# Weight-block sums moved from VectorE to GpSimd and one tile later, and two chunks' second statistics moved behind the transposes

**Profiler page.** How to read it: one execution, slowest core, us unless ns; L and a number is a source line. 1 busy time by engine, 2 the same in 40 slices (tenths; PEclk the granted TensorE clock), 3 DMA queues, 4 the chain that set the end, 5 groups by cost and what they waited for, 6 DMA issues and landing times.

```text
span 2520.8 us, 40868 instructions; the slowest of 8 cores (2511.2 to 2520.8 us)
## 1 busy us (share of the span) xinstructions
PE 2386.9 (95%) x11724; PEld 1105.0 (44%) x11724; DVE 2116.6 (84%) x3439; ACT 1157.7 (46%) x1768; POOL 1614.4 (64%) x1136
## 2 busy tenths in 40 slices
PE   8899986997999999999999999999999999999898
PEld 3345432442444444444444444444444444444363
DVE  5877776889898989989898999989898998989813
ACT  3552451460553626354462635355373635446270
POOL 5763283293693957678494867759495766949560
PEclk9999987998999999999999999999999999999999
DMA  9889499597677677766677776667767676665652
GB/s 177 185 153 207 165 231 265 194 274 257 202 238 238 201 267 219 252 200 240 227 225 257 224 270 212 242 213 232 247 217 268 218 248 201 240 231 200 243 176 102
DMA packets 92939, 558.25 MB, mean 221 GB/s; under 512 B 12433, under 2 KB 14737, under 8 KB 34353
## 3 DMA queue, kind: packets, MB, share of 16 engines
q1 hardware_dynamic: 75490, 478.99, 55.9%
q0 software_dynamic: 17232, 76.65, 14.7%
HBM read 536.51 MB, written 64.21 MB: 238 GB/s over the span
## 4 chain that ended last, share of the span: by engine, by line
PE 68%; DVE 13%; issue 7%; DMA 6%; POOL 3%; ACT 2%; DVEq 0%; SPq 0%; ACTq 0%; POOLq 0%
PE bank L475 30%; PE bank L536 20%; PE bank L344 7%; PE bank L493 4%; DMA sb_tmp<-wscr 4%; DVE sb_xrt L1239 3%; PE bank L438 2%; DMA wscr<-sb_tmp 2%; DVE sb_stat L1245 2%; DVE sb_stat L1393 1%; DVE sb_vext L1075 1%; PE bank L453 1%; DVE sb_stat L1258 1%; PE bank L575 1%; POOL sb_xrt L1769 1%
## 5 line engine op out<-in xcount | busy, mean ns | idle before, releaser
L1097 DVE SCALAR_TENSOR_TENSOR bank<-sb_vext,sb_params,bank 128x512 f32<-128x512 f32 x1740 | 1152.9, 751 | 0.0
L475 PE MATMUL bank<-sb_hT,sb_wring 128*128 128x512 bf16 x3904 | 850.2, 380 | 11.8 <-DMA sb_wring<-wscr 10.8
L475 PEld LDWEIGHTS bank<-sb_hT,sb_wring 128*128 128x128 bf16 x3904 | 382.4, 98 | 474.5 <-issue 18.1
L536 PE MATMUL bank<-sb_wring,sb_rb 128*128 128x512 bf16 x2496 | 552.2, 382 | 20.4 <-DVE sb_xrt L1364 8.0
L900 ACT ACTIVATE sb_rtmp<-bank 128x512 f32<-128x512 f32 (+1 forms) x525 | 308.0, 587 | 219.9 <-PE bank L475 216.1
L536 PEld LDWEIGHTS bank<-sb_wring,sb_rb 128*128 128x128 bf16 x2496 | 245.7, 98 | 320.7 <-issue 30.9
L910 ACT ACTIVATE sb_rb<-sb_rtmp 128x512 bf16<-128x512 f32 (+1 forms) x524 | 326.0, 622 | 49.6 <-ACT sb_rtmp L900 1.9
L344 PE MATMUL bank<-sb_xT,sb_wring 128*128 128x512 bf16 x1440 | 336.6, 390 | 0.0
L1765 POOL TENSOR_TENSOR sb_xrt<-sb_xrt,sb_hT 128x512 f32<-128x512 f32 x26 | 33.0, 1269 | 339.6 <-DVE sb_hT L1377 339.6
L790 ACT ACTIVATE sb_tmp<-sb_acc 128x512 f32<-128x512 f32 x64 | 38.3, 624 | 440.3 <-DVE sb_acc L1106 380.8
L438 PE MATMUL bank<-sb_wring,sb_mix 128*128 128x512 bf16 x1024 | 226.7, 382 | 0.5 <-ACT sb_mix L858 0.3
(11 more groups left out here) (190 smaller groups left out, 2785.3 us busy)
## 6 DMA issues: line engine op xcount, KB each, us to landing
sb_wring<-wscr SPq DMA_DIRECT2D x383, 1024.0 KB, 6.4
sb_xrt<-xp SPq DMA_DIRECT2D x64, 512.0 KB, 11.8
yp<-sb_xrt POOLq DMA_DIRECT2D x60, 512.0 KB, 3.7
sb_wring<-wblk POOLq DMA_DIRECT2D x21, 1024.0 KB, 17.9
wscr<-sb_wring SPq DMA_DIRECT2D x18, 1024.0 KB, 14.9
sb_xT<-xpt POOLq DMA_DIRECT2D x15, 1024.0 KB, 16.0
sb_xrt<-wblk POOLq DMA_DIRECT2D x4, 1024.0 KB, 15.6
sb_tmp<-wscr SPq DMA_DIRECT2D x4, 1024.0 KB, 21.3
```

What stands on the lines that cost most here:

```text
L475: mm = pe.e.matmul(out, w[:, k, i * 128:(i + 1) * 128], HT(t)[:, k, 0:T], start=k == 0, stop=k == 7)
L536: mm = pe.e.matmul(o[:], a, w[:, k, :], start=frees is not None and q + k == 0, stop=q == 1 and k == 7, skip_group_check=frees is None)
L1097: dve.e.scalar_tensor_tensor(out=o[:], in0=src, scalar=wk, in1=o[:], op0=ALU.mult, op1=ALU.add).then_inc(s_tap.h, s_tap.tick((t, c, k)))
```

**Old kernel.**

| | before |
|---|---|
| median of 3 runs | 2590.87 us (2525.7 to 2870.58) |
| the profiled execution | 2521.87 us, span 2520.8 us |
| spans of the 8 cores | 2511.2 to 2520.8 us |
| mean granted TensorE clock | 0.974 to 0.979 |
| busy, TensorE / VectorE | 2386.9 us (95%) / 2116.6 us (84%) |
| busy, GpSimd / ScalarE | 1614.4 us (64%) / 1157.7 us (46%) |
| DMA | 558.25 MB, mean 221 GB/s |

**Computes.**

```python
def trunk_layer(x, hist_pool, hist_conv, pos0, ...):
    z = x @ w_in + b_in                       # (B, L, 512 + 2*512)
    u, a, g = z[..., :512], z[..., 512:1024], z[..., 1024:]
    v = a * sigmoid(g)                        # GLU
    mix = concat([pool_mixer(u_ext), conv_mixer(v_ext)])
    # pool_mixer: windowed mean (2/4/8/16) minus the token, a 128x128 map, a scale
    # conv_mixer: causal depthwise conv (31 taps), LayerNorm over channels, silu
    h = layer_norm(ALPHA * x + mix @ w_out + b_out, ln1_g, ln1_b)
    f = square(relu(h @ w_up)) @ w_down       # hidden width 4096
    y = layer_norm(ALPHA * h + f, ln2_g, ln2_b)
    return y, u_ext[:, -15:], v_ext[:, -30:]
```

**Patch.** The seven-product form now holds for tiles 4 to 14 (it was 2 to 14), and the sums of weight blocks are made in tiles 2 and 3 (they were made in tiles 1 and 2). GpSimd makes them, two half-width sets of four sums per tile, and writes them out by its own DMA queue; VectorE makes none. Each half has four buffers of its own (`HOMES`), borrowed from tiles that are idle then, so a set is loaded at once. In the tiles after a seven-product tile (5 to 14) the second statistics of chunks 2 and 3, with their norm on ScalarE and their output rows on GpSimd, come later: VectorE makes them after the transposed rows are written, ScalarE within the up projection, GpSimd between its windows. The two small operations for the negative mean change their form.

```diff
-W0 = 2
-WSUM = {1: 0, 2: 1}
+W0 = 4
+WSUM = {2: 0, 3: 1}
...
+        HOMES = (("M0", "R0", "R1", "M1"), ("H0", "L", "H1", "P"))
+        WSRC, WDST = (13, 17, 19, 15), (21, 25, 27, 23)
...
+        POSTC = (2, 3)
+        POST_ACT = {5: 2, 8: 3}
+        X_AT = (5, 6, 9, 10)
+        POST = lambda i: 0 < i < last and wino(i - 1)
...
 # act_prep(t, 0): tmp free again
-                    act.wait_ge(s_ts["M"], (t - 1, 1))
+                    act.wait_ge(s_ts["M0"], t - 1)
+                    act.wait_ge(s_ts["M1"], t - 1)
...
 # act_program, tile i
-                        act_ynorm(i - 1, c)
+                        if not (POST(i) and c in POSTC):
+                            act_ynorm(i - 1, c)
...
+                    if POST(i) and mc in POST_ACT:
+                        act_ynorm(i - 1, POST_ACT[mc])
...
 # dve_program, tile i
-                if i > 0 and wino(i - 1):
+                if POST(i):
+                    for r in range(2):
+                        dve_last_cols(i - 1, r)
+                        dve_bn2(i - 1, 1, r)
+                        dve_var2(i - 1, r)
...
+                    dve_nmean2(i - 1, 0)
+                    dve_nmean2(i - 1, 1)
+                elif i > 0 and wino(i - 1):
...
+                if POST(i):
+                    for c in POSTC:
+                        dve_bn2(i - 1, 0, c)
+                        dve_bn2(i - 1, 1, c)
+                        dve_var2(i - 1, c)
                 step(taps, 10)
+                if POST(i):
+                    for c in POSTC:
+                        dve_nmean2(i - 1, c)
...
-                if i in WSUM:
-                    step(taps, 20)
-                    dve_wsum_a(i)
-                    step(taps, 22)
-                    dve_wsum_b(i)
-                    step(taps, 52)
-                else:
-                    step(taps, 94)
+                step(taps, 94)
...
+        def pool_wsum(t, n):
+            a, b, c, d = (home[k] for k in HOMES[n])
+            steps = ((a, b, a, (0, 1)), (b, c, b, (2,)), (c, c, a, ()), (d, d, c, (3,)))
+            for m, (o, x, y, needs) in enumerate(steps):
+                for j in needs:
+                    pool.wait_ge(s_tl[HOMES[n][j]], t)
+                if m >= 2:
+                    pool.wait_ge(s_tc, (t, n, (0, 2)[m - 2]))
+                pool.e.tensor_tensor(out=o, in0=x, in1=y, op=ALU.subtract).then_inc(s_tc.h, s_tc.tick((t, n, m)))
+                if m:
+                    pool_wsum_out(t, n, m - 1)
+            pool_wsum_out(t, n, 3)
+        def pool_wsum_out(t, n, m):
+            k = HOMES[n][m]
+            pool.wait_ge(s_tc, (t, n, m))
+            pool.e.dma_start(out=wscr[WDST[m] + WSUM[t]][:, n * 2048:n * 2048 + 2048]..., in_=home[k]).then_inc(...)
...
 # pool_program, tile i, behind pool_h(i, c) and ahead of pool_x1(nx, c)
+                if i in WSUM:
+                    pool_wsum(i, 0)
+                    pool_wsum(i, 1)
...
+        def sp_wsum_in(t, n):
+            if n == 0:
+                sp.wait_ge(s_wo, (t, 1, 3))
+                sp.wait_ge(s_mixc, (t, 3))
+                sp.wait_ge(s_v, (t + 1, 3))
+            else:
+                sp.wait_ge(s_a2, (t, 3))
+                sp.wait_ge(s_up, (t, 31))
+                sp.wait_ge(s_d, (t + 1, 3))
+            for k, b in zip(HOMES[n], WSRC):
+                sp_scratch_done(b + WSUM[t])
+                sp.e.dma_start(out=home[k], in_=wscr[b + WSUM[t]][:, n * 2048:n * 2048 + 2048]...).then_inc(...)
...
 # sp_program, between the reloads of tile i
-                    if i in WSUM and 4 <= k < 11:
-                        if k == 4:
-                            sp_wsum_in(i)
-                        elif k == 7:
-                            sp_wsum_out(i)
-                        elif k == 8:
-                            sp_wsum_in2(i)
-                        elif k == 10:
-                            sp_wsum_out2(i)
...
+                    if i in WSUM and k in (8, 12):
+                        sp_wsum_in(i, k // 12)
+                    if nx and wino(i - 1) and k in X_AT:
+                        sp_x(nx, X_AT.index(k))
+                    elif nx and not wino(i - 1) and 4 <= k < 8:
                         sp_x(nx, k - 4)
```

More of the change, by code:

```diff
@@ L174, in emit @@
         mix = sb("mix", [128, 8, TT], BF16)
-        ptmp = [sb(f"ptmp{i}", [128, PH + TT]) for i in range(2)]
+        ptmpb = sb("ptmp", [128, 2, PH + TT])
+        ptmp = [ptmpb[:, i, :] for i in range(2)]
         fixb = sb("fixb", [128, 16])
@@ L209, in emit @@
               acc[:].rearrange("p a n -> p (a n)").bitcast(BF16)[:, 2048:4096].rearrange("p (a n) -> p a n", a=8)]
-        wsR = [a.rearrange("p a n -> p (a n)") for a in s3][::-1]
+        two = lambda a: a.rearrange("p (a n) -> p a n", a=2)
         wsM = tmpb[:].rearrange("p a n -> p (a n)").bitcast(BF16)
-        wsL = lnb[:].bitcast(BF16)
+        wsH = hT[:].rearrange("p a n -> p (a n)")
+        home = {"M0": two(wsM[:, 0:2048]), "M1": two(wsM[:, 2048:4096]),
+                "R0": two(s3[1].rearrange("p a n -> p (a n)")), "R1": two(s3[0].rearrange("p a n -> p (a n)")),
+                "H0": two(wsH[:, 0:2048]), "H1": two(wsH[:, 2048:4096]), "L": two(lnb[:].bitcast(BF16)[:, 0:2048]),
+                "P": ptmpb[:].bitcast(BF16)[:, :, 0:1024]}
+        HOMES = (("M0", "R0", "R1", "M1"), ("H0", "L", "H1", "P"))
+        WSRC, WDST = (13, 17, 19, 15), (21, 25, 27, 23)
         hTf = hT[:].rearrange("p a n -> p (a n)").bitcast(F32)
@@ L250, in emit @@
         s_dg, s_pa = ev("diag"), ev("tap_sum")
-        s_tl = {k: ev("w_sums_in_" + k, 16) for k in ("R0", "R1", "M", "L")}
-        s_ts = {k: ev("w_sums_out_" + k, 16) for k in ("R0", "R1", "M", "L")}
+        s_tl = {k: ev("w_sums_in_" + k, 16) for k in HOMES[0] + HOMES[1]}
+        s_ts = {k: ev("w_sums_out_" + k, 16) for k in HOMES[0] + HOMES[1]}
         s_tc = ev("w_sums")
@@ L835, in act_mean_sq @@
                 act.wait_ge(s_lnA, ln_before(t))
+            if not smp(t) and t - 1 in WSUM:
+                act.wait_ge(s_ts["L"], t - 1)
             act.wait_ge(s_st, t)
@@ L876, in act_hT @@
             T = TW(t)
+            if not smp(t) and t - 1 in WSUM:
+                act.wait_ge(s_ts["H0"], t - 1)
+                act.wait_ge(s_ts["H1"], t - 1)
             if before(t) is not None and wino(t - 1):
@@ L1184, in dve_sum_step @@
             dve.wait_ge(*conv_of(t, c))
-            if not smp(t) and t - 1 in WSUM:
-                dve.wait_ge(s_ts["L"], t - 1)
             if c == 1:
@@ L1257, in dve_nmean1 @@
             dve.wait_ge(s_rs1, (t, c))
-            dve.e.scalar_tensor_tensor(out=s[0:n, 16:17], in0=s[0:n, 12:13], scalar=-1.0, in1=s[0:n, 15:16], op0=ALU.mult,
-                                       op1=ALU.mult).then_inc(s_m1.h, s_m1.tick((t, c)))
+            dve.e.tensor_scalar(out=s[0:n, 16:17], in0=s[0:n, 12:13], scalar1=s[0:n, 15:16], scalar2=-1.0, op0=ALU.mult,
+                                op1=ALU.mult).then_inc(s_m1.h, s_m1.tick((t, c)))
         def dve_hT_half(t, p, half):
@@ L1289, in dve_hT @@
             T = TW(t)
+            if not smp(t) and t - 1 in WSUM:
+                dve.wait_ge(s_ts["H0"], t - 1)
+                dve.wait_ge(s_ts["H1"], t - 1)
             if before(t) is not None and wino(t - 1):
@@ L1307, in dve_y1 @@
                                 op=ALU.add).then_inc(s_y1.h, s_y1.tick((t, h, c)))
[L1309 to L1331, removed]
         def dve_first_cols(t, r):
@@ L1405, in dve_nmean2 @@
             dve.wait_ge(s_rs2, (t, c))
-            dve.e.scalar_tensor_tensor(out=s[0:n, 16:17], in0=s[0:n, 12:13], scalar=-1.0, in1=s[0:n, 15:16], op0=ALU.mult,
-                                       op1=ALU.mult).then_inc(s_m2.h, s_m2.tick((t, c)))
+            dve.e.tensor_scalar(out=s[0:n, 16:17], in0=s[0:n, 12:13], scalar1=s[0:n, 15:16], scalar2=-1.0, op0=ALU.mult,
+                                op1=ALU.mult).then_inc(s_m2.h, s_m2.tick((t, c)))
         def dve_program():
@@ L1437, in dve_program @@
                 taps = dve_taps(nx) if nx else iter(())
-                if i > 0 and wino(i - 1):
+                if POST(i):
[3 more added lines that the diff above has]
+                        dve_var2(i - 1, r)
+                    for c in (2, 3):
+                        if c not in POSTC:
+                            dve_bn2(i - 1, 0, c)
[4 more added lines that the diff above has]
+                elif i > 0 and wino(i - 1):
                     for r in range(2):
@@ L1460, in dve_program @@
                     dve_glu(nx, 0)
+                    if POST(i) and 2 not in POSTC:
+                        dve_nmean2(i - 1, 2)
                     dve_glu(nx, 1)
@@ L1662, in pool_window @@
             L, u, d = PH + T, U(t)[:, g, :], MIX(t)[:, g, :]
+            if t - 2 in WSUM:
+                pool.wait_ge(s_ts["P"], t - 2)
             if t == 0:
@@ L1746, in pool_hidden @@
             if k == 3:
-                if t in WSUM:
-                    pool.wait_ge(s_ts["R0"], t)
```

(28 more changed lines are left out.)

**Forecast.** The prediction took TensorE to bound the kernel, losing time where something reaches it late. From 2521.9 us it took 40 for the first tiles and 18 for the start of tiles 5 to 14: 2464 us, between 2438 and 2500.

**After the run.** Change in run time: +0.44%.

The changed kernel took 2539.76 us (median of 20 runs, 2523.31 at the lowest), the kernel before 2525.36 us beside it. The ratio is 1.0044, 95% interval 1.0024 to 1.0064: a little slower, where 2464 us was forecast. In some executions of either kernel the cores of one die ran at a lower granted clock and took up to 2870.58 us; the ratio is of the others. The profiled execution took 2523.31 us, its span 2522.3 us, against 2521.87 and 2520.8 us; it is the fastest of the 20 runs, so differences between profiled executions come out some 16 us smaller than those between medians. Nearly equal times hide two large opposite moves. This is the windows view of the changed kernel, from transposes to transposes of tiles 1, 2, 3 and then 6; its columns are those of the earlier trace rows.

A forecast was written before the change was run, and what follows sets the result against it.

The forecast's parts named there:

- The first tiles, with the weight sums moved to GpSimd: Tiles 1 to 3: sums off VectorE, blocking stores off the reload queue; 158, 155 and 155 us, 40 us gained.
- 32 more matmuls: Tiles 2 and 3 return to 256 down matmuls, each added one about 0.216 us: 6.9 us more per tile.
- TensorE's 29.2 us of wait at the transposes: Start of tiles 5 to 14: putting off VectorE's statistics frees about 3.6 us, part returns later; 1.8 us a tile, 18 in all.
- The strongest way to be slower: Down projections of tiles 2 and 3: weight blocks starved, some 30 us each, statistics gain nothing; about 2540 us.

**Why the prediction was wrong.**

**What decided the outcome.** The forecast was 2464 us, between 2438 and 2500; 2539.76 us was measured. The change was slower because the statistics put off made GpSimd reach its four bias additions to the next x rows 10 us later in each seven-product tile, on top of VectorE's eight hidden sums. These took 13.66 us in place of 4.98, and TensorE waited 8.2 us in each tile for the addition behind them. With the statistics back in place, and the rest of the change kept, the kernel took 2434.96 us; with the statistics put off but the four additions placed in two gaps between VectorE's sums, it took 2440.66 us. With VectorE's program untouched and GpSimd alone delayed, the same wait (8.1 us a tile) appeared. That the additions and the sums missed each other in the kernel before, by 0.03 us in one tile, was luck, as nothing orders them. The seven-product tile's 10.1 us (151.26 against 141.11) are that wait, 2.5 us more of TensorE busy time, less some 0.6 us of wait at the transposes that the change did remove; by the mean of nine tiles (150.4 against 141.0) the loss is 9.4 us a tile. The busy time grew by the clock, as two windows of one tile of the changed kernel show (length, then TensorE busy and the rest, the granted clock third from the end):

```profile
1149.00:1158.20 9.20, 1.02 (x5) 0.29 (x3) 9.20 (x13) 1.35 (x3) 1.42 (x1) 0.85 0.62 215
1158.20:1170.00 11.80, 11.77 (x46) 5.00 (x47) 9.55 (x17) 3.83 (x6) 0.00 (x0) 0.83 0.35 111
```

While TensorE stood still the granted clock fell to 0.85 of full speed on average, and it was 0.83 in the 12 us behind, that is, for part of the time at its 1.2 GHz level; in the kernels without the wait such a tile has 1.00 as a whole, and here 0.98.

**The trace bears out a rule on the way.** The Trainium skill, page "SBUF — State Buffer", section "SBUF: two separate sides", says that VectorE and GpSimd share a pair of ports under an exclusive lock, and that a VectorE instruction with two SBUF inputs is shut out while a GpSimd instruction that reads SBUF holds it. The rows agree: a hidden sum of 0.68 us took up to 2.84 us beside additions of 2.8 us each (2.36 us alone), while the convolution's taps, which read one tensor from SBUF and one from PSUM, kept their mean of 0.75 us (0.746 us after, 0.751 before). The prediction counted VectorE's time alone in this part of the change and put the move of GpSimd's work in the tile at nothing, without a reason. The rule would have asked what VectorE does at the moment to which GpSimd is moved.

**Step by step.**

- *The first tiles, with the weight sums moved to GpSimd: 40 us gained.* Right in the mechanism and near in size. The sums fitted (GpSimd busy 117 us of 147), the reload queue no longer stood behind them, and TensorE never waited for weights in the tiles that make the sums. Tiles 1 to 3 gained 54.7 us, some 7 of them by the mean's new form; eight-product tiles took 147.3 to 147.7 us and not the 155 forecast. By whole kernels the sums and the later start of the seven products are worth 39.5 us (2474.5 with the mean's new form alone, 2434.96 with this part added).
- *32 more matmuls cost 6.9 us in each of two tiles.* Right: an undisturbed eight-product tile takes 147.3 us, a seven-product one 140.2 to 141.1.
- *TensorE's 29.2 us of wait at the transposes, in ten tiles, come from VectorE's four statistics; put off, they would win 1.8 us a tile, 18 us in all.* This is the step that failed, twice. The wait was mostly due to one 128x1 operation that took 2.23 in place of 0.16 us, under a GpSimd multiplication. With only its form changed the wait fell to 2.8 us in ten tiles. The statistics, once nothing collides, are worth 0.5 us a tile at most (140.60 against 141.11, 0.3 us by the mean of nine tiles). And the 10 us by which the move made GpSimd late were not priced at all: they cost 9.4 us a tile, 90 us between the profiled executions and about 105 us between the medians, where 18 were to be won.
- *The new form of the mean was left out of the sum.* It was the largest gain of the change, 47 us in the kernel before with nothing else changed. The trace of the kernel before carried it openly: its chain of waits held a piece of 2.23 or 2.24 us for this operation at the start of each of three tiles in a row, at 665, 811 and 957 us.
- *The strongest way to be slower is that the sums and their transfers starve the ring of weight blocks.* Nothing of the kind happened; TensorE waited once for a weight reload from the scratch in the whole changed kernel, 6.8 us, in tile 1. That the time still came out near the 2540 us named for this case is chance.

In one line: from about 2521 us, less 47 (form of the mean), less 40 (first tiles), plus 105 (the collision) gives 2539. This is no check of its own, since each part is the difference of two whole kernels in a row; what supports the last part is the loss in the tiles themselves, 9.4 us each by the mean of nine, and the rest of the 105 us is the difference between the profiled execution (2523.31) and the median.

**What stays open.** Why GpSimd ends up 10 us late is read from the trace and not tested piece by piece. In the tile shown it stands idle 5.82 and 1.20 us for the statistics put off on VectorE and 2.69 us for the rows that ScalarE norms from them, 9.7 us in all, ahead of work that it did without such waits before:

```profile
1059.81 0.55 POOL L1733 TENSOR_TENSOR sb_stat<-sb_stat,sb_mhalf 128x1 f32<-128x1 f32 x1 [5.82 <-DVE sb_stat L1401]
1061.56 0.55 POOL L1733 TENSOR_TENSOR sb_stat<-sb_stat,sb_mhalf 128x1 f32<-128x1 f32 x1 [1.20 <-DVE sb_stat L1401]
...
1073.29 2.37 POOL L1754 TENSOR_TENSOR sb_xrt<-sb_xrt,sb_row 128x1024 f32<-128x1024 f32 x1 [2.69 <-ACT sb_xrt L952]
```

The profiled execution of the kernel in which GpSimd alone was late took 2552.16 us, 29 us more than that of the changed one. Some 9 us of it are tile 4, which the delay reaches there and not in the changed kernel, and some 14 us the first tile of the slowest core, at a lower granted clock; why that core lost them is open.

**What to carry to other kernels.**

Before moving work on GpSimd, or putting a wait ahead of it, list what it then runs beside. In these traces a VectorE instruction with two SBUF tensors that began under a GpSimd instruction on SBUF was in most cases stretched past that one's end, however small it was itself; where VectorE's were already running, GpSimd's was stretched. An operation on the critical chain whose longest duration is many times its median is to be looked at first: change its form so that it reads one tensor and a per-partition scalar, or move the GpSimd work into a gap where VectorE reads PSUM.

**What the runs showed of the hardware.**

- A VectorE operation on 128x1 numbers took 2.23 us and not 0.16 under a GpSimd instruction of 2.35 us; written with a per-partition scalar operand, it was never above 0.216 us. So a second column of numbers, given as a scalar, was not held up as a second SBUF tensor was.
- The delay is not paid once: the four hidden sums that ran beside four additions took 9.03 us, the typical one 2.83 us. One channel sum of 0.68 us took 6.78 us, beside three additions of 6.94 us in all, so it was held past more than one. GpSimd lost less beside the hidden sums: its four additions took 11.07 us and not 9.31. Beside channel sums that were already running, one addition took 4.96 us and the sums nothing more.
- A bf16 subtraction of 128x2048 on GpSimd took 4.07 us (3.84 in two of 16), a bf16 one of 128x1024 2.1 us, an f32 addition of 128x1024 2.36 us.
